# Products of probabilities and values of two prompt heads together, with two buffers of turned probabilities

**Trace summary.** One profiled execution on the slowest core, in us unless ns is written; L12 is line 12 of the kernel. 1 busy time (PEld: TensorE's weight loads), 2 busy tenths in 40 slices (PEclk: granted clock), 3 DMA queues, 4 the chain that ended last, 5 costly groups with the idle time before them and its releaser, 6 DMA issues. The chain is left out here.

```text
span 3056.7 us, 56023 instructions
## 1 busy us (share of the span) xinstructions
PE 2976.0 (97%) x20297; PEld 1824.5 (60%) x20297; DVE 1589.0 (52%) x3551; ACT 1038.6 (34%) x2159; POOL 328.0 (11%) x465
## 2 busy tenths in 40 slices
PE   7999999999999999999999999999899999999999
PEld 4666666655555565555456667666455555655554
DVE  3665655545665545554145565556456555455531
ACT  1333333323434434442023333334134444344410
POOL 1110000001111101110000001000111111111100
PEclk9999999999999999999999999999999999999999
DMA  7000000013122212223520000000411222122222
GB/s 269 27 17 17 17 17 17 14 54 106 48 55 59 58 44 59 59 79 111 192 92 17 16 19 26 13 9 14 127 48 49 60 55 61 44 56 61 95 91 79
DMA packets 192166, 179.57 MB, mean 59 GB/s; under 512 B 93769, under 2 KB 171666, under 8 KB 189842
## 3 DMA queue, kind: packets, MB, share of 16 engines
q1 hardware_dynamic: 190144, 175.18, 18.6%
q10 hardware_dynamic: 1746, 0.81, 0.1%
HBM read 153.41 MB, written 22.50 MB: 58 GB/s over the span
## 5 line engine op out<-in xcount | busy, mean ns | idle before, releaser
L1303 DVE TENSOR_REDUCE w_in<-w_in 128x8 f32<-128x512 f32 x512 | 351.2, 686 | 577.7 <-ACT w_in L805 574.3
L1802 PE MATMUL ps<-w_uk,region 128*128 128x512 f32 x1248 | 588.2, 599 | 1.3
L1415 PE MATMUL ps<-w_in,xT 128*128 128x256 f32 (+9 forms) x1952 | 547.6, 434 | 2.9 <-DVE xT L924 2.9
L1415 PEld LDWEIGHTS ps<-w_in,xT 128*128 128x128 f32 (+1 forms) x1952 | 353.6, 185 | 157.1 <-issue 73.7
L1802 PE MATMUL ps<-w_uk,xT 128*128 128x512 f32 x800 | 383.6, 607 | 0.9 <-ACT w_in L805 0.3
L805 ACT ACTIVATE w_in<-ps 128x512 f32<-128x512 f32 x512 | 305.8, 597 | 217.2 <-PE ps L1802 201.2
L1802 PEld LDWEIGHTS ps<-w_uk,region 128*128 128x128 f32 x1248 | 216.6, 191 | 191.9 <-issue 191.1
L536 POOL TENSOR_TENSOR rs<-us,mhalf 128x1 f32<-128x1 f32 (+4 forms) x132 | 130.9, 991 | 1413.4 <-DVE us L964 759.0
L1802 PEld LDWEIGHTS ps<-w_uk,xT 128*128 128x128 f32 x800 | 141.8, 195 | 128.0 <-issue 128.0
L784 ACT COPY region<-ps 128x512 f32<-128x512 f32 x156 | 91.5, 586 | 279.4 <-PE ps L1789 278.1
L1789 PEld LDWEIGHTS ps<-ident,region 128*128 128x128 f32 x960 | 116.8, 142 | 109.3 <-issue 109.2
(11 more groups left out here) (389 smaller groups left out, 3928.8 us busy)
## 6 DMA issues: line engine op xcount, KB each, us to landing
region<-in_cache_ckv SPq DMA_DIRECT2D x480, 128.0 KB, 2.0
w_in<-in_w_in SPq DMA_DIRECT2D x16, 1240.0 KB, 11.3
mix_rows<-xn SPq DMA_DIRECT2D x16, 512.0 KB, 2.9
region<-in_cache_kpe SPq DMA_DIRECT2D x512, 16.0 KB, 1.8
region<-in_w_out SPq DMA_DIRECT2D x8, 1024.0 KB
xt<-in_x_prompt SPq DMA_DIRECT2D x11, 512.0 KB, 4.1
xt<-x_mid SPq DMA_DIRECT2D x11, 512.0 KB, 4.9
region<-in_w_mem_kv SPq DMA_DIRECT2D x2, 2048.0 KB, 23.9
```

The lines of the kernel that those rows point to most:

```text
L1303: tell(dve.tensor_reduce(pst[:, 0, j * H:j * H + H], heads(sqb[:, j % 2, :], H), X, ALU.add), s.pkn_red, np_)
L1415: ins = mm(out, xT[:, k, 0:T], w_in[:, k, c0:c0 + w], start=k == 0, stop=k == KD - 1)
L1802: ins = mm(ps[:, 2 + j % 2, :], page[:, o_:o_ + P], w_uk[:, c, :], start=c == 0, stop=c == 1)
```

**Timings so far.**

- time, median of 3 runs: 3052.71 us (3043.8 to 3052.93)
- the profiled execution: 3058.52 us
- its span: 3056.7 us
- TensorE (PE) busy: 2976.0 us, 97%
- VectorE (DVE) busy: 1589.0 us, 52%
- ScalarE (ACT) busy: 1038.6 us, 34%
- mean granted TensorE clock: 0.986

**Task.**

```python
SEQ, MLA_HEADS, V_DIM, Q_BLOCK = 1024, 8, 64, 128

def block(inp):                       # one block of 128 queries, all heads
    qi, pi = inp
    sc = jnp.einsum('bqhd,bkhd->bhqk', qi, k).astype(jnp.float32) * MLA_SCALE
    sc = jnp.where(pos[None, :] <= pi[:, None], sc, NEG_INF)
    p = jax.nn.softmax(sc, axis=-1).astype(c.dtype)
    return jnp.einsum('bhqk,bkr->bqhr', p, c)
...
mla_o = jnp.einsum('blhr,rhd->blhd', mla_lat, w_uv).reshape(b, L, MLA_WIDTH)
```

**Modification.** A second buffer for the turned probabilities is laid over a part of `ws`, and head h uses buffer h % 2. TensorE's product with the values of head 1 moves behind the turn of head 2 and the scores of head 4, so that it stands right ahead of that of head 2; likewise 3 with 4 and 5 with 6. Heads 0 and 7 stay as they were. On tiles 0 to 3 (t < 4) the turned blocks fill one bank, and the heads now alternate between banks 0 and 1. On tiles 4 to 7 they fill both banks, so TensorE waits for the copies of the head before it turns head 2, 4 or 6.

```diff
--- before.py
+++ after.py
@@ -173,6 +173,7 @@
         U = sb("U", [P, 3 * 1024])
         pt = U[:, 0:2048].rearrange("p (b n) -> p b n", b=2)
         ptT = U[:, 2048:3072].rearrange("p (j n) -> p j n", j=8)
+        ptTs = (ptT, ws[:, 256:1280].rearrange("p (j n) -> p j n", j=8))
         qt = U[:, 0:1024].rearrange("p (c n) -> p c n", c=2)
         qrz = U[:, 1024:3072].rearrange("p (q n) -> p q n", q=4)
 
@@ -723,7 +724,7 @@
                                 probs(h + 1)
                             if t >= 4:
                                 act.wait_ge(s.pT_ps, m * H + h + 1)
-                                tell(act.copy(ptT[:, 4:t + 1, :], ps[:, 1, 0:(t - 3) * P].rearrange("p (j n) -> p j n", n=P)),
+                                tell(act.copy(ptTs[h % 2][:, 4:t + 1, :], ps[:, 1, 0:(t - 3) * P].rearrange("p (j n) -> p j n", n=P)),
                                      s.pT_evac_a, (4 * L + t - 4) * H + h)
                             if h == 0:
                                 act.wait_ge(s.gates_ps, 2 * n + 2)
@@ -1147,7 +1148,7 @@
                             if 0 < h < H - 1:
                                 maxima(h + 1)
                             dve.wait_ge(s.pT_ps, m * H + h + 1)
-                            tell(cp(ptT[:, 0:min(t + 1, 4), :], ps[:, 0, 0:min(nk, 512)].rearrange("p (j n) -> p j n", n=P)), s.pT_evac_v, m * H + h)
+                            tell(cp(ptTs[h % 2][:, 0:min(t + 1, 4), :], ps[:, h % 2 if t < 4 else 0, 0:min(nk, 512)].rearrange("p (j n) -> p j n", n=P)), s.pT_evac_v, m * H + h)
                             if h == 0:
                                 maxima(1)
                             if h == 2:
@@ -1632,14 +1633,23 @@
                         pe.wait_ge(s.qT_evac, m + 1)
                         pe.wait_ge(s.go_ready, n + 1)
                         pe.wait_ge(s.mo_ready, m + 1)
+                        def transposed(h):
+
+                            pe.wait_ge(s.pT_evac_v, m * H + h + 1)
+                            if t >= 4:
+                                pe.wait_ge(s.pT_evac_a, (4 * L + t - 4) * H + h + 1)
+
                         scores(0)
                         project(ps[0:T, 3, :], T, O_GMLA, H * VD).then_inc(s.gates_ps, 1)
                         pe.wait_ge(s.v_evac, m + 1)
                         for h in range(H):
                             nh = m * H + h
                             pe.wait_ge(s.p_ready, nh + 1)
+                            if t >= 4 and h in (2, 4, 6):
+                                transposed(h - 1)
                             for j in range(t + 1):
-                                ins = tp(ps[:, j // 4, (j % 4) * P:(j % 4) * P + P], pt[:, h % 2, j * P:j * P + P], ident[:])
+                                b = j // 4 if t >= 4 else h % 2
+                                ins = tp(ps[:, b, (j % 4) * P:(j % 4) * P + P], pt[:, h % 2, j * P:j * P + P], ident[:])
                             ins.then_inc(s.pT_ps, 1)
                             if h == 0:
                                 pe.wait_ge(s.gates_ready, n_gates(n) + 2)
@@ -1656,11 +1666,10 @@
                                 project_gv(t + 1)
                             if h == 7:
                                 project_mq(t + 1)
-                            pe.wait_ge(s.pT_evac_v, nh + 1)
-                            if t >= 4:
-                                pe.wait_ge(s.pT_evac_a, (4 * L + t - 4) * H + h + 1)
-                            for j in range(t + 1):
-                                ins = halves(ps[:, 2, VD * h:VD * h + VD], ptT[:, j, :], vv[:, j, VD * h:VD * h + VD], P, j == 0, j == t)
+                            for h_ in {0: (0,), 2: (1, 2), 4: (3, 4), 6: (5, 6), 7: (7,)}.get(h, ()):
+                                transposed(h_)
+                                for j in range(t + 1):
+                                    ins = halves(ps[:, 2, VD * h_:VD * h_ + VD], ptTs[h_ % 2][:, j, :], vv[:, j, VD * h_:VD * h_ + VD], P, j == 0, j == t)
                         ins.then_inc(s.o_ps, 1)
                         continue
```

**Predicted.** The prediction took TensorE to bound the kernel where the change acts. It summed 9 us from 48 removed groups of half products and 2 us from small-tile waits to 11 us, giving 3042 us, between 3030 and 3056.

**After the run.** About level: a run takes 0.23% less time than it did.

| | before | after |
|---|---|---|
| time, median of 14 runs | 3051.52 us (3043.8 to 3060.09) | 3043.1 us (3040.84 to 3050.53) |
| ratio to before | | 0.9977, 95% interval 0.9966 to 0.9988 |
| span of the profiled execution | 3056.7 us | 3039.2 us |
| mean granted TensorE clock in it | 0.986 | 0.990 |
| TensorE busy | 2976.0 us | 2955.8 us |

The kernel became 0.23% faster, 7 us by the ratio. The two profiled executions differ by 17.5 us, more than twice that. The granted clock is one part of it, and so the span isn't the figure to explain. What can be compared is the length of a single prompt tile, since the stretches at half clock (1.2 and not 2.4 GHz) lie outside tiles 1 to 7. It is taken from the tile's first scores matmul. On tile 7 it ends with the last product with the values.

The account below looks back on a forecast made before the run.

Parts of the forecast that it names:

- hiding VectorE's copy: At the last prompt tile, VectorE's copy of the turned probabilities sits inside TensorE's 3.88 us per head, so hiding it buys nothing.
- A join was priced at 0.19 us: On the 16 prompt tiles, each removed group of half products saves 0.24 us, less 0.05 us for the turn's new place.
- The allowance: On prompt tiles, 0.05 us allowed for each turn that now follows a mask product in place of a removed group.
- 48 joins: Three pairs on 16 prompt tiles remove 48 groups of half products, 48 x 0.19 = 9 us gained.
- The waits of the small tiles: TensorE's 3.4 us of copy waits mostly go, its 4.0 us of exponential waits may grow; 2 us gained.
- the later exponential: TensorE's wait before turns for ScalarE's exponential, 4.0 us, may grow as scores and turn follow each other closer.
- The rival of 25 us: From the fifth tile, turns of heads 2, 4, 6 wait for copies, plus late small-tile exponentials: 3068 us; given little, slower 0.07.
- The total of 11 us: Whole kernel: 9 us from fewer groups of half products and 2 us from small-tile waits, giving 3042 us.
- A fall of over 0.3%: Whole kernel faster by over 0.3%, chance 0.58; within 0.3%, chance 0.35; slower, chance 0.07.

**Why the time fell by a quarter of a per cent and not more.**

The time fell because TensorE pays for each change between full products (128x128) and half products (128x64), and the new order has five groups of half products in a tile instead of eight. On tile 7 one group instead of two saves 0.26 us in two heads (7.50 against 7.76 us), and on the tiles 4 to 7 the three joins bring 0.59 to 0.85 us a tile. It fell no further because on tiles 1 to 3 the turn of the probabilities, brought forward by the joining, waits for its exponential: there 18 joins brought 0.7 us in all. With the two buffers but the old order the kernel took 3052.05 us, a ratio of 0.9998 to before, and tiles 1 to 7 kept their lengths within 0.03 us. With the products of heads 1, 3 and 5 still put off behind the next head's turn, but not joined, it took 3054.05 us, a ratio of 1.0014 (1.0004 to 1.0023), and tiles 4 to 6 had lost the whole gain. So the gain is the joining, not the buffers and not the delay.

Point by point, against the prediction of 3042 us (from 3052.71 us, a fall of 11 us):

- TensorE bounds the prompt tiles, and hiding VectorE's copy buys nothing on the long ones. Right: with the buffers alone tile 7 stayed at 46.32 us.
- A join was priced at 0.19 us: 0.09 us for entering the half products, 0.15 us for leaving them, less 0.05 us allowed for a turn behind a mask product. The mechanism held, the size was too low. On tile 7 two heads went from 7.76 to 7.50 us and the tile from 46.32 to 45.48 us, 0.28 us for each join. The allowance was the mis-sized part: a turn starts 0.06 us behind the mask product (614.12 to 614.18 us), as scores do, and then the way to the next scores is 0.88 instead of 0.92 us, so the new neighbours cost nothing. Over 48 joins 9 us were counted, and at full worth it is 48 x 0.28 = 13 us.
- The waits of the small tiles were counted as 2 us gained. This is the step that failed, in its sign. The 3.4 us of waits for the copy did go, but the waits of the turn for the exponential rose from 4.0 to 10.2 us. At 0.28 us a join, tiles 1 to 3 of the two layers should have gained 5.0 us, and they gained 0.7. The prediction named the later exponential, but set no price of its own on it in the sum; on tile 1 the scores between two turns last 0.5 us, where they last 1.8 us on tile 7.
- Why the exponential comes late there: without the product between them, the turn of heads 2, 4 and 6 follows the scores so closely that ScalarE and VectorE, with the maximum, the gate and the next tile's rows in their queues, set the pace. On tile 1 of layer 0 the turns of heads 2, 4 and 6 start 0.54, 0.88 and 0.28 us behind their mask products, where 0.06 us is enough: 1.5 us lost. The kernel before lost 0.9 us there, as its products of heads 1 to 4 waited for VectorE's copy (0.31, 0.32, 0.74 and 0.17 us behind the mask product, where 0.15 is enough). Work of the next tile behind the turns came late too, by 0.5 us after and 0.3 us before. The new order thus loses some 0.8 us more, and that is what its three joins are worth. Taking the maxima away from both orders did not bring the gain back (layer 0, tile 1: 56.67 us joined, 56.46 us in the old order). Taking away the gate's work and most of the copy of the next tile's rows as well did: in layer 1, 55.24 against 56.19 us on tile 1, 58.36 against 59.39 us on tile 2, 61.68 against 62.56 us on tile 3. So a join is worth about as much on a short tile as on a long one (0.25 us on tile 1, with the waits that are left taken off), and what ate it is that the two other engines were not ready. The gate's work and the rows' copy were not taken away one by one, nor with the maxima left in, so their shares stay open.
- The rival of 25 us lost in waits for the copies on the long tiles did not come: tiles 4 to 7 of both layers gained 6.2 us, where 24 joins at 0.28 us are 6.7 us, and TensorE waited once, 0.2 us, for ScalarE's copy.
- The total of 11 us came near the 7 us by the ratio (8.4 us between the medians) partly by luck, as two misses of opposite sign are in it. The joins were counted 4 us too low (9 us, and 13 at full worth). Of these 13 us, 4.3 were lost on tiles 1 to 3, 0.5 on tiles 4 to 7, and most of the 1.7 us of tile 0 did not show; so beside the joins some 6 us were lost, where 2 us were counted as gained. A fall of over 0.3% was held likelier than one within 0.3%, and the measured 0.23% is within it.

On tile 7 a half product starts 0.15 us behind the mask product, and another full product starts 0.06 us behind it. The Trainium skill, TensorEngine Tiling (Array Packing), section "Key Properties", says that changing the tiling mode drains TensorE. The trace agrees in that time is lost where the products change between 128x128 and 128x64; the drain itself is not a row of it.

Tile 0 was 0.84 and 1.03 us shorter, but hardly by the order: with the buffers alone, and the same 6.8 us at half the clock in it as after (10.2 us before), it was 0.64 and 1.10 us shorter too. How much of it is the clock and how much the buffers stays open. Without tile 0, tiles 1 to 7 of the two layers are 6.9 us shorter, in line with the 7 us of the ratio.

**What to carry to other kernels.**

Where TensorE is the bound, count the changes between matmul shapes and not only the columns: each group of half-width products cost about 0.28 us here beside its work with 32 products, and 0.25 us with 8. Joining groups brings the next step of a chain forward, so look on the shortest tile at whether the engines that feed it can keep up; on tiles 1 and 2 they could not, and the whole gain went into their waits. Time each piece by itself in the trace when the effect is a few microseconds, since a single whole execution scatters more than that.

**What the runs showed of the hardware.**

A bf16 mask product ahead of fp32 products costs no change of the kind that half products do: the scores, and now the turn, start 0.06 us behind it (611.04 to 611.10 us before, 614.12 to 614.18 us after, on tile 7 of layer 0).

The mean granted clock of an execution goes with its time. Of the runs of the kernel before, the seven at 0.990 took 3049.5 us on average, the six at 0.992 3044.8 us and the four at 0.986 3059.6 us, a spread of 15 us that goes with the clock, twice what the change brought. The nine runs of the changed kernel at 0.990 took 3042.2 us on average, 7.3 us less than before at the same clock. In the profiled executions TensorE was granted 1.2 GHz and not 2.4 for 86 us in all before and for 59 us after. With the two buffers and the old order it was 52 us, and the span 3042.5 us, with tiles 1 to 7 as long as before. One of the stretches lies in tile 0 of each layer, where TensorE stands in short waits: it was busy 4.0 of the 5 us ahead of the fall in layer 0 before (3.4 us after), and all of the 5 us behind the rise. What makes the same stretch 6.8 us in one execution and 10.2 us in another is not shown by these runs.
